# Two stacked blocks on one core: the first queries' keys chosen by the 16 left out, with three smaller moves in the attention

## What was changed

For the first query block, the mask is subtracted the other way round, so that keys after the query come out largest; 2 rounds then mark the 16 keys of 144 that are left out, on a reversed view of the scores. The schedule of 8 + 32 rounds ahead of the loop stays, and the loop takes one round a pair from pair 3 on until none is left. One reciprocal serves both heads of a pair. The scaling of the residual goes from pairs 23 to 30 of the loop to the tiles of the output projection. The last key block is turned as 16 columns, and its value products use 16 rows.

```diff
@@ -604,7 +606,9 @@
 
 
         OUT_SPLIT, FIRST_CHOICE = len(PAIRS) - 8, 3
-        XT_PAIR = len(PAIRS) - KD - 1
+
+
+        ROUNDS_TO = list(itertools.accumulate([(keys(0) - TOPK) // 8] + [TOPK // 8] * (NPAIR - 1)))
 
         z_dram = nc.dram_tensor("z_gates", (DI, T), F32, kind="Internal").ap()
         g_dram = nc.dram_tensor("glu_parts", (DI, T), F32, kind="Internal").ap()
@@ -1349,8 +1353,9 @@
                     pe.wait_ge(p_ready, 2 * p + h + 1)
                     for j in range(i + 2):
 
-                        dst = to[:, h, j * P:(j + 1) * P] if j < 4 else to[:, 2 + p % 2, h * P:(h + 1) * P]
-                        ins = pe.transpose(dst, PB[:, (2 * p + h) % 6, j * P:(j + 1) * P], ident)
+                        n = P if j <= i else NM
+                        dst = to[0:n, h, j * P:(j + 1) * P] if j < 4 else to[0:n, 2 + p % 2, h * P:(h + 1) * P]
+                        ins = pe.transpose(dst, PB[:, (2 * p + h) % 6, j * P:j * P + n], ident)
                 ins.then_inc(pT_ps, 1)
 
             def with_values(p):
@@ -1362,8 +1367,9 @@
                 vals = Vm if kind == "mla" else VS
                 for j in range(i + 2):
                     for h in range(2):
-                        ins = pe.matmul(PS[h * 64:h * 64 + 64, 2 + p % 2, 2 * P:3 * P], vals[:, j, (2 * hp + h) * 64:(2 * hp + h + 1) * 64],
-                                        PT2[p % 2][:, h, j * P:(j + 1) * P], start=j == 0, stop=j == i + 1)
+                        n = P if j <= i else NM
+                        ins = pe.matmul(PS[h * 64:h * 64 + 64, 2 + p % 2, 2 * P:3 * P], vals[0:n, j, (2 * hp + h) * 64:(2 * hp + h + 1) * 64],
+                                        PT2[p % 2][0:n, h, j * P:(j + 1) * P], start=j == 0, stop=j == i + 1)
                 ins.then_inc(pv_out_ps, 1)
 
             for p in range(EARLY, len(PAIRS) + 3):
@@ -2709,7 +2715,11 @@
                 ins.then_inc(acc_used, 1)
                 dve.wait_ge(acc_used, n + 1)
                 if hp == 3 and c0 + w == keys(i):
-                    link(tt(acc_of(i), acc_of(i), causal(i), ALU.subtract))
+                    if i == 0:
+
+                        link(tt(acc_of(i), causal(i), acc_of(i), ALU.subtract))
+                    else:
+                        link(tt(acc_of(i), acc_of(i), causal(i), ALU.subtract))
 
 
 
@@ -2717,11 +2727,17 @@
 
             def select(rounds):
                 for _ in range(rounds):
-                    i, last = chosen[0] // (TOPK // 8), chosen[0] % (TOPK // 8) == TOPK // 8 - 1
+                    i = next(i for i in range(NPAIR) if chosen[0] < ROUNDS_TO[i])
                     chosen[0] += 1
+                    last = chosen[0] == ROUNDS_TO[i]
+
+                    taken_from = acc_of(i)[:, ::-1] if i == 0 else acc_of(i)
                     link(dve.max(top8[:], acc_of(i)))
-                    link(dve.match_replace(out=acc_of(i), in_to_replace=top8[:], in_values=acc_of(i), imm_value=TAKEN))
-                    if last:
+                    link(dve.match_replace(out=taken_from, in_to_replace=top8[:], in_values=taken_from, imm_value=TAKEN))
+                    if last and i == 0:
+                        link(ts(acc_of(i), acc_of(i), TAKEN, -LOW, ALU.is_equal, ALU.mult))
+                        link(tt(acc_of(i), acc_of(i), causal(i), ALU.add))
+                    elif last:
                         link(ts(acc_of(i), acc_of(i), TAKEN, 1.0, ALU.is_equal, ALU.subtract))
                         link(stt(out=acc_of(i), in0=acc_of(i), scalar=LOW, in1=causal(i), op0=ALU.mult, op1=ALU.add))
 
@@ -2766,9 +2782,9 @@
                     .then_inc(oa_ready, 1)
 
             def inverse_sums(p):
-                for n in (2 * p, 2 * p + 1):
-                    dve.wait_ge(exp_ready, n + 1)
-                    dve.reciprocal(mx[:, n % 6, 2:3], mx[:, n % 6, 1:2]).then_inc(rsum_ready, 1)
+                dve.wait_ge(exp_ready, 2 * p + 2)
+                both_heads = slice(2 * p % 6, 2 * p % 6 + 2)
+                dve.reciprocal(mx[:, both_heads, 2:3], mx[:, both_heads, 1:2]).then_inc(rsum_ready, 2)
 
             dve.wait_ge(pb_zero, 1)
             for p, (kind, i, hp) in enumerate(PAIRS):
@@ -2787,15 +2803,10 @@
                     tile = tiles["ukvv"][2]
                     dve.wait_ge(tile_done, tile.t + 1)
                     dve.tensor_copy(Vm[:, 4, :], PS[:, 2 * tile.slot, :]).then_inc(slot_free[tile.slot], 1)
-                if 0 <= p - FIRST_CHOICE < 3 * TOPK // 16:
+                if p >= FIRST_CHOICE and chosen[0] < ROUNDS_TO[-1]:
                     select(1)
                 inverse_sums(p)
-                if 0 <= p - XT_PAIR < KD:
-
-                    k = p - XT_PAIR
-                    stt(out=XT[:, k, :], in0=XT[:, k, :], scalar=pv[:, PV_FIN + k:PV_FIN + k + 1], in1=rs1[:], op0=ALU.mult, op1=ALU.mult)\
-                        .then_inc(normed, 1)
-            assert chosen[0] == NPAIR * (TOPK // 8)
+            assert chosen[0] == ROUNDS_TO[-1]
             output(len(PAIRS) - 4)
 
             for n in (2 * len(PAIRS) - 2, 2 * len(PAIRS) - 1):
@@ -2816,8 +2827,10 @@
 
             for i in range(4, KD):
                 low("oa", i, OA[:, i, :], OAh[:, i, :], OAl[:, i, :])
-            norm_applied(dve, "fin")
             for i, tile in enumerate(tiles["attn_out"]):
+                stt(out=XT[:, i, :], in0=XT[:, i, :], scalar=pv[:, PV_FIN + i:PV_FIN + i + 1], in1=rs1[:], op0=ALU.mult, op1=ALU.mult)\
+                    .then_inc(normed, 1)
+                dve.wait_ge(normed, PLAIN["fin"] + i + 1)
                 dve.wait_ge(tile_done, tile.t + 1)
                 tt(XT[:, i, :], XT[:, i, :], PS[:, 2 * tile.slot, :], ALU.add).then_inc(slot_free[tile.slot], 1)
                 sum_squares("ffn", i - 1)
```

More of the change, by code:

```diff
@@ L2 @@
 from contextlib import ExitStack
+import itertools
 import numpy as np
```

## The program it belongs to

```python
score = jnp.einsum('bqh,bqhk->bqk', wib, jax.nn.relu(logits))
score = jnp.where(causal[None], score, -jnp.inf)
_, sel = lax.top_k(score, topk)              # topk = 128
valid = sel <= qpos[None, :, None]
...
s = jnp.einsum('bqhd,bqkhd->bhqk', qb, k_sel) * scale
s = jnp.where(valid[:, None], s, -jnp.inf)
p = jax.nn.softmax(s, axis=-1).astype(v.dtype)
return jnp.einsum('bhqk,bqkhd->bqhd', p, v_sel)
```

## The kernel as it stood

| | us |
|---|---|
| median of 3 runs | 1668.16 (1664.58 to 1668.89) |
| the profiled execution, its span | 1664.5 |
| PE busy | 1625.8 (98%) |
| PE weight load busy | 1296.2 (78%) |
| VectorE busy | 1003.7 (60%) |
| ScalarE busy | 713.9 (43%) |
| GpSimd busy | 474.9 (29%) |

### One profiled run, no edit

How to read it: one execution, slowest core, us unless ns; L and a number is a source line. 1 busy time by engine, 2 the same in 40 slices (tenths; PEclk the granted TensorE clock), 3 DMA queues, 4 the chain that set the end, 5 groups by cost and what they waited for, 6 DMA issues and landing times.

```text
span 1664.5 us, 24805 instructions
## 1 busy us (share of the span) xinstructions
PE 1625.8 (98%) x10072; PEld 1296.2 (78%) x10072; DVE 1003.7 (60%) x1569; ACT 713.9 (43%) x1112; POOL 474.9 (29%) x169
## 2 busy tenths in 40 slices
PE   9999999999999998999999999999999999999998
PEld 7778688888778786778887886786778888888887
DVE  4356635786999999984672755998963212222123
ACT  4482433334555567655433333327763322222122
POOL 2221124342000000000434431234773344344332
PEclk9999999999999999999999999999999999999999
DMA  5232013235655454556643321221003333322322
GB/s 177 77 101 76 27 52 99 79 101 162 141 145 142 123 150 114 119 137 212 225 134 115 101 74 52 76 57 52 1 1 102 92 86 101 101 80 80 99 87 86
DMA packets 268311, 167.98 MB, mean 101 GB/s; under 512 B 90811, under 2 KB 248854, under 8 KB 268070
## 3 DMA queue, kind: packets, MB, share of 16 engines
q1 hardware_dynamic: 256592, 146.45, 31.6%
q10 hardware_dynamic: 11158, 18.08, 3.2%
q0 software_dynamic: 448, 1.88, 0.3%
HBM read 144.87 MB, written 16.78 MB: 97 GB/s over the span
## 4 chain that ended last, share of the span: by engine, by line
PE 82%; DVE 9%; SPq 3%; ACT 3%; issue 1%; DMA 1%; ACTq 0%; DVEq 0%
PE PS L728 23%; PE PS L729 23%; PE PS L730 23%; SPq L2945 2%; SPq L2955 1%; PE PS L1365 1%; PE PA L957 1%; DVE ring_lo L2162 1%; PE PS L1353 1%; PE PA L981 1%; PE PA L1315 1%; PE PA L1194 1%; PE PA L985 1%; PE PA L1080 1%; DMA KM<-GS 1%
## 5 line engine op out<-in xcount | busy, mean ns | idle before, releaser
L2890 POOL TENSOR_TENSOR ring_lo<-ring,ring_hi 128x2048 fp32r<-128x2048 f32 (+2 forms) x90 | 393.8, 4376 | 1103.7 <-ACT ring_hi L1515 1101.2
L1515 ACT ACTIVATE ring_hi<-ring 128x2048 fp32r<-128x2048 f32 (+2 forms) x121 | 221.0, 1827 | 205.9 <-PE PS L730 167.7
L729 PE MATMUL PS<-U3l,ring_hi 128*128 128x512 f32 x352 | 139.9, 397 | 0.0
L728 PE MATMUL PS<-U3h,ring_hi 128*128 128x512 f32 x352 | 139.4, 396 | 0.0
L730 PE MATMUL PS<-U3h,ring_lo 128*128 128x512 f32 x352 | 138.9, 395 | 0.0
L2833 DVE TENSOR_TENSOR SF<-PS,rs 128x512 f32<-128x512 f32 x22 | 15.2, 691 | 162.7 <-PE PS L730 162.7
L728 PE MATMUL PS<-HT5h,ring_hi 128*128 128x512 f32 x256 | 105.5, 412 | 0.0
L730 PE MATMUL PS<-HT5h,ring_lo 128*128 128x512 f32 x256 | 101.4, 396 | 0.0
L729 PE MATMUL PS<-HT5l,ring_hi 128*128 128x512 f32 x256 | 101.2, 395 | 0.0
L2063 ACT ACTIVATE SF<-SF 128x512 f32<-128x512 f32 x22 | 13.9, 631 | 171.1 <-DVE SF L2833 171.1
L2162 DVE TENSOR_TENSOR ring_lo<-ring,ring_hi 128x2048 fp32r<-128x2048 f32 x31 | 70.5, 2286 | 18.6 <-ACT ring_hi L1515 18.5
(11 more groups left out here) (509 smaller groups left out, 4091.6 us busy)
## 6 DMA issues: line engine op xcount, KB each, us to landing
ring<-in_gla_w_in SPq DMA_DIRECT2D x20, 1024.0 KB, 5.2
ring<-in_s_w_in SPq DMA_DIRECT2D x16, 1024.0 KB, 6.0
ring<-in_s_w_glu SPq DMA_DIRECT2D x16, 1024.0 KB, 5.8
ring<-in_w_gate SPq DMA_DIRECT2D x22, 512.0 KB, 4.0
ring<-in_w_up SPq DMA_DIRECT2D x22, 512.0 KB, 5.2
ring<-in_w_down SPq DMA_DIRECT2D x16, 704.0 KB, 4.5
ring<-in_w_in SPq DMA_DIRECT2D x9, 1024.0 KB, 5.2
ring<-in_gla_w_out SPq DMA_DIRECT2D x8, 1024.0 KB, 5.6
```

The source lines that it names most:

```text
L728: pe.matmul(dst, w[0], x[0], start=start, stop=False)
L729: pe.matmul(dst, w[0], x[1], start=False, stop=False)
L1515: act.activation(ring_hi[:, n % NSLOT, 0:plan.size[n]], ring[:, n % NSLOT, 0:plan.size[n]], ACT.Copy)\
L2890: pool.tensor_tensor(ring_lo[:, n % NSLOT, at], ring[:, n % NSLOT, at], ring_hi[:, n % NSLOT, at].bitcast(F32), ALU.subtract).then_inc(wlo ...
```

## Forecast, written ahead of the run

VectorE was taken to bound the kernel where the change acts first, TensorE from about 1170 us. About 8.5 us more before the pairs and 1 us less in them made +7.5 us: 1676 us, between 1668 and 1682.

## Timing with the edit

The edit cost 0.66% of the run time.

The changed kernel takes 1678.76 us (median, 1674.24 to 1683.08); the kernel of before, beside it, 1668.70. The ratio is 1.0066, with a 95% interval of 1.0055 to 1.0076: 10.1 us slower. I had forecast 1676 us.

The account below looks back on a forecast made before the run.

Parts of the forecast that it names:

- the main cause: Before the pairs: 40 rounds keep fixed places, so narrowest rounds vanish and wider move up, about 0.27 us per 128-column step.
- the first term: Before the pairs: 9.0 us for wider rounds plus 1.0 for finishing the third mask earlier; first scores about 8.5 us later.
- the slack of 1.4: Between the last rotation and the first scores of the pairs: some 1.4 us of VectorE's added 10 us would not show.
- The bank reads: At the rotations before the pairs: PE meets the same delay, about 8.5 us, where a rotation needs its bank read.
- The step that failed: In the pairs: turning 16 columns still streams 128, so 8 turns stay near 1.02 us and 16 value products too.
- the other terms of the loop: In the pairs: wider rounds, moved finishing, joint reciprocals, pairs 13 to 15 and perhaps 1 us of bubbles; -1 us in the sum.
- the four that carry a figure: In the pairs: first eight rounds widen 400 to 528 columns +2.2, finishing moves +0.2, joint reciprocals -1, pairs 13 to 15 -1.5.
- The 1 us that the joint reciprocals were to save: In the pairs: one reciprocal for both heads saves 0.08 us a pair, about 1 us.
- The strongest way to the other side: In 19 pairs: 16-row turns and products cost almost nothing, saving 0.5 us each, near 1667 us; within 0.3% 0.20, faster 0.10.
- What was hidden: In the pairs: later rounds and eight residual scalings were hidden behind TensorE, and have slack beside the output tiles.

## Afterwards

### Why the prediction was right, and where a term was off

The forecast was 1676 us (1668 to 1682), slower with a chance of 0.70. It was 1678.76, slower by 10.1. The direction and the main cause were right; one step in the loop of pairs was wrong, and the size of the first term was a little off. The two misses have opposite signs, and that the median came within 3 us is in part luck. From the last mask of the index scores to the first reduction of the loop, 8.5 us more were forecast and 7.3 measured; in the loop 1 us less was forecast, and 2.4 more measured.

**The main cause** is the place of the rounds. The change drops 14 of the 64 rounds of key selection, all of them on 144 columns. The places ahead of the loop of pairs still take 40 rounds, so 14 wider ones move up into them, where VectorE already runs without idle. With that part of the change alone the kernel took 1675.04 us, 6.7 over before (1.0043, 1.0029 to 1.0057), and the stretch ahead of the loop 101.4 us for 94.2. With 18 rounds beside the rotations for 32, and the rest of the change kept, it took 1671.55, 3.3 over before.

**The first term**: forecast were 10 us more VectorE work before the pairs, 1.4 us of slack, and the first scores 8.5 us later. Counted from the mask of the third query block (block 2), the copy of the rotated keys, which follows the last rotation, came 8.2 us later, the first scores 6.8 and the first reduction 7.3. So the slack of 1.4 was right, and so are the 10 us: the rounds ahead of the copy take 9.1 us more, and finishing the third mask there 1.0. But some operations of VectorE are stretched where GpSimd works, and these stretches shrank from 10.4 to 8.6 us (each operation's time less that of its undisturbed like). The two largest of before, and GpSimd's operations at those times (start us, us, instruction):

```profile
1061.40 5.43 DVE L2706 SCALAR_TENSOR_TENSOR acc<-RL,WI,acc 128x264 f32<-128x264 f32 x2
...
1075.36 4.98 DVE L2672 TENSOR_TENSOR QS<-QS,ro 128x512 f32<-128x512 f32 x1
```

```profile
1061.95 4.59 POOL L2890 TENSOR_TENSOR ring_lo<-ring,ring_hi 128x2048 fp32r<-128x2048 f32 x1 [25.77 <-ACT ring_hi L1515]
1074.89 4.90 POOL L2890 TENSOR_TENSOR ring_lo<-ring,ring_hi 128x2048 fp32r<-128x2048 f32 x1 [8.35 <-ACT ring_hi L1515]
```

The same two after the change:

```profile
1070.13 5.43 DVE L2712 SCALAR_TENSOR_TENSOR acc<-RL,WI,acc 128x264 f32<-128x264 f32 x2
...
1084.98 3.25 DVE L2675 TENSOR_TENSOR QS<-QS,rt 128x512 f32<-128x512 f32 x1
```

```profile
1070.15 4.60 POOL L2903 TENSOR_TENSOR ring_lo<-ring,ring_hi 128x2048 fp32r<-128x2048 f32 x1 [27.22 <-ACT ring_hi L1521]
1083.08 4.60 POOL L2903 TENSOR_TENSOR ring_lo<-ring,ring_hi 128x2048 fp32r<-128x2048 f32 x1 [8.34 <-ACT ring_hi L1521]
```

Two 264-column accumulations take 1.02 us elsewhere and 5.43 here; each stretched operation ends 0.3 to 0.8 us after GpSimd's subtraction. 10.0 - 1.8 makes the 8.2 measured. How long an operation is held goes with when it meets the subtraction; that is read from the traces, and no run took the subtractions away. The Trainium skill, "SBUF — State Buffer", section "Who interferes with whom", says that a VectorE instruction with two inputs in SBUF contends with a GpSimd instruction that reads SBUF; the rows agree.

**The bank reads**: the prediction had TensorE meet the delay where a rotation needs its bank read. It waits there 4.2 us after the change, and not at all before.

**The step that failed** is that, in a pair of the third query block, "8 turns stay near 1.02 us and 16 value products too". The turns stayed; the products took 1.17 us, and about 0.15 us more in every pair whatever the number of key blocks. The pairs were forecast to take 1 us less and took 2.4 more. With the last block turned and multiplied whole again they took 99.8 us for 102.2, and the kernel 1675.79 us (1.0053, 1.0039 to 1.0067, against before); with only the turn made whole, 16 products still took 1.17. The time's interval overlaps with that of the changed kernel (1.0055 to 1.0076); it is the traces that show the 2.4 us. So the other terms of the loop cancel (99.8 us before too), and the whole 2.4 is the 16-row products. The prediction's sum had these other terms at 1 us less; the four that carry a figure (+2.2, +0.2, -1 and -1.5) add up to 0.1 less, and 0.0 was measured. The 1 us that the joint reciprocals were to save did not come: with single reciprocals, and the scaling back in the loop, it took 99.8 us as well. The weight loads show how the products got longer. First before, then after: line, operands (rows*columns of the weights), count | busy us, mean ns | idle before and what ended it:

```profile
L1365 PEld LDWEIGHTS PS<-PT,VS 128*64 128x64 f32 x224 | 11.9, 136 | 2.9 <-issue 2.5 <-ACT PT L2024 0.4
L1365 PEld LDWEIGHTS PS<-PT,Vm 128*64 128x64 f32 x224 | 11.9, 136 | 2.7 <-issue 2.7
```

```profile
L1371 PEld LDWEIGHTS PS<-PT,Vm 128*64 128x64 f32 x160 | 8.4, 136 | 3.5 <-issue 3.5
L1371 PEld LDWEIGHTS PS<-PT,VS 128*64 128x64 f32 x160 | 8.4, 136 | 3.5 <-issue 3.3 <-ACT PT L2030 0.2
...
L1371 PEld LDWEIGHTS PS<-PT,Vm 16*64 16x64 f32 x64 | 3.1, 129 | 2.7 <-issue 2.7
L1371 PEld LDWEIGHTS PS<-PT,VS 16*64 16x64 f32 x64 | 3.1, 129 | 2.7 <-issue 2.7
```

A narrow load is a little shorter (129 ns for 136), but 2.7 us of idle now stand ahead of each kind of narrow load. The weight loads of one pair in their order, before and then after (start us, us, instruction, [idle before <-releaser]; "issue" is time in which the engine waited for nothing that the profile shows):

```profile
1194.59 0.86 PEld L1353 LDWEIGHTS PS<-con,PB 128*128 128x128 f32 x8 [0.57 <-ACT PT L2022]
1195.61 0.85 PEld L1365 LDWEIGHTS PS<-PT,VS 128*64 128x64 f32 x16 [0.17 <-issue]
1196.63 0.52 PEld L1315 LDWEIGHTS PA<-Km,Qm 96*128 96x128 f32 x3 [0.17 <-issue]
```

```profile
1208.12 0.81 PEld L1358 LDWEIGHTS PS<-con,PB 128*128 128x128 f32 x8 [0.57 <-ACT PT L2028]
1209.14 0.64 PEld L1371 LDWEIGHTS PS<-PT,Vm 128*64 128x64 f32 x12 [0.22 <-issue]
1209.95 0.19 PEld L1371 LDWEIGHTS PS<-PT,Vm 16*64 16x64 f32 x4 [0.17 <-issue]
1210.31 0.30 PEld L1321 LDWEIGHTS PA<-KS,QS 64*128 64x128 f32 x4 [0.17 <-issue]
```

Before, the 16 loads of the products follow one another beside the products without a pause, in 0.85 us. A pause of 0.17 us stands ahead of them, where the turns give way to products, and another behind them, ahead of the loads for the next scores. After, one more pause of 0.17 us stands inside the series, where 128-row weights give way to 16-row ones: 0.64 + 0.17 + 0.19 makes 1.00 us for 0.85, the 0.15 by which the series got longer. So the price of such a step stood in the trace of before, as 2.7 us of idle ahead of the 16 series of each kind. The idle ahead of the whole loads rose too, but with the turn made whole it is back at 2.8 and 2.7 us while 16 products still take 1.17; that rise goes with the narrow turns and not with the longer series. The pause stands in all 32 pairs, and only 2.4 of its 5.4 us show: in the changed kernel the chain of waits runs through VectorE until 1181.7 us, and has the products of 20 pairs on it after that.

Why the array does not load the 16-row weights beside running products was not tried. The Trainium skill, "TensorE: Matmul & The Clock Gate", section "Why this matters for your kernels", says that a single matmul over 32 rows takes the time of one over 128. The products themselves agree (293 ns for 283, by the groups of matmuls); the series does not.

**The strongest way to the other side** was that 16-row turns and products cost almost nothing, with 1667 us. It was wrong in sign: the products cost 2.4 us, and the narrow turns gave back 0.4 us at most (the loop took 102.2 us with them and 102.6 with whole turns, one trace each).

**What was hidden stayed hidden** in the changed kernel: with the rounds placed as in the change, the joint reciprocals and the scaling beside the output tiles changed nothing measurable (201.3 us with them, 201.2 without, from the mask of the third query block to the output projection). With 24 rounds left in the loop, as before the change, the two together made it about 1 us shorter by the traces (98.8 us for 99.8). With whole products and only two narrow rounds beside the index scores, the 10.5 us of VectorE work that the change saves gave 1666.50 us against 1667.13, a ratio of 1.0003 (0.9992 to 1.0015), which is no difference: ahead of the loop VectorE spent 19.2 us in waits, nearly all for TensorE, which sets the pace there.

### What to carry to other kernels

When work is taken out of a queue whose places are fixed, ask which work moves up into the places that are left, and whether the engine has idle there. Dropping the cheapest items can load a full stretch with dearer ones. And a matmul over fewer rows need not be a cheaper matmul: here, in a series with whole ones, it stopped the weight loads from running beside the products for 0.17 us, a pause that the trace of the kernel before already had between its turns and its products.

### What the runs showed of the hardware that was not expected

- A change from 128-row to 16-row weights within a series of products held the weight loads back by 0.17 us and made the series 0.15 us longer: 5.4 us of idle ahead of the narrow loads in 32 pairs, of which 2.4 us showed in the time of the pairs. Pauses of 0.17 us stood in the kernel of before too, where loads of 128x128 gave way to 128x64, and those to 96x128.
- A turn of 16 columns took as long as one of 128 (eight turns of a pair, two of them narrow, took 1.02 us as eight wide ones did), though its weight load took 90 ns for 141.
- VectorE operations of 0.7 us took up to 5.0 us beside GpSimd's subtractions of 4.6 to 5.0 us, and a pair of 1.0 us took 5.4. The sum over the stretch ahead of the loop was 10.4 us before and 8.6 after the change, and between 2.6 and 16.9 us with the rounds in other places.
